# Order of the delta-rule state, the attention probabilities and the att-out product in a two-layer decoder step

## The chip, the cores and the metric

The kernel runs on one core of a Trainium2 chip. The metric is the device time of one execution in microseconds (us). The kernel before took 2722.7 us in the median of three runs (2721.51 to 2722.96). Engines are named as in the profile: PE is the matrix engine, DVE the vector engine, ACT the scalar (activation) engine, POOL GpSimd, SP the engine that starts most transfers.

## The reference, cut to what matters

Two decoder layers work on a prompt of 512 tokens and on eight sample tokens at once, with the same weights, all in float32. In each layer two things run side by side after the input projection. One is the gated delta rule over the prompt, in 8 chunks of 64 tokens for 4 heads. Each chunk needs the state that the one before left:

```python
def step(S, xs):
    qd_c, kd_c, val_c, kcd_c, attn_c, dl_c = xs
    v_new = val_c - jnp.einsum('bhck,bhkv->bhcv', kcd_c, S)
    o = jnp.einsum('bhck,bhkv->bhcv', qd_c, S) + jnp.einsum('bhij,bhjv->bhiv', attn_c, v_new)
    S = S * dl_c[..., None, None] + jnp.einsum('bhck,bhcv->bhkv', kd_c, v_new)
    return S, o
```

The other is differential attention of the prompt, 4 heads by 4 blocks of 128 queries, causal, with two softmax maps for each head:

```python
s1 = jnp.einsum('bqhd,bkhd->bhqk', q1, k1).astype(jnp.float32) * scale + bias
s2 = jnp.einsum('bqhd,bkhd->bhqk', q2, k2).astype(jnp.float32) * scale + bias
attn = jax.nn.softmax(s1, axis=-1) - lam * jax.nn.softmax(s2, axis=-1)
return jnp.einsum('bhqk,bkhv->bqhv', attn, v.astype(jnp.float32))
```

Before and after this stage stand large products (feed-forward, input and output projections), which take most of the time.

## The kernel before, in words

Each engine has its own program, written out by hand in program order, and runs it strictly in that order. An instruction waits on semaphores for what it needs. Nothing is scheduled by a planner: the order of the Python code is the order on the engine. The names in `track(...)` (for example `a_pe`, `d_dve`) list the steps of one engine in the order in which they raise its semaphore, so a list must follow the order of the code.

The stage that the change touches is a loop over 18 steps (`for i in range(NI + 2)`, NI = 16), once per layer. Step i works on attention item i, which is head i // 4 and query block q = i % 4; an item of block q has 128 (q + 1) keys, so 128, 256, 384 or 512 columns. Two steps make one chunk of the delta rule: an even step makes the new values, an odd one the new state. On each engine a step does, in this order:

- PE: the two score products of item i (`att_scores`, L974, it waits for the maxima of item i - 1); in steps 6, 10 and 14 the product of the probabilities with v for the head that is complete (`att_out`, L989, 8 passes); the turning (transposing) of the probabilities of item i - 2, q + 1 tiles (`att_tr`, issued at L715, it waits for the probabilities from DVE); in every fourth step the turning of two chunks' outputs (`scan_turn`, L715); the delta rule's new values (`scan_new`, L1003 and L1007, it waits for the state from DVE) in even steps or the state's increment (`scan_state`, L1017) in odd ones; in even steps the chunk's output (`scan_out`, L1032 and L1035); in every fourth step the turning of the next head's v (`att_tok`, L715); and 0 to 2 products of the sample tokens with cached values (`value`, L945).
- DVE: bias and row maxima of item i, written as raw scores into the buffer `sc[q % 2]` (`att_max`, L2032 and the negated maximum `nm` at L2035; it waits for the scores, and for the turning of item i - 2, since that frees the buffer); the scaling of item i - 1 into probabilities (`att_probs`, L2040 to L2045: reciprocal of the sums, times lambda, scale one map, add the other; it waits for the exponentials from ACT); then the delta rule's `scan_new` (values times beta, `vn`, L1680) in even steps, or in odd steps `scan_state`: the new state S from the decayed one Sd and PE's increment, and after a drain the next decayed state Sd (both L1680, a helper line).
- ACT: the copy of att-out, the copy of the turned probabilities (`aT`), the delta rule's copies, the exponentials of item i with their sums, and in the last steps the split of the next weights (`whi`) and of the normalised input (`Hh`), all at L1245.
- POOL: the ALiBi bias of heads 2 and 3 (`bias`, L1669), each started by the last maximum of head 0 or 1.

After step 17 PE makes the last att-out and a small product for the sample tokens, and goes on with the gate products (L667).

Of the kernel before, what the change touches and what calls it, by code (L numbers as in the profile page):

```python
# [141 lines left out]
def hybrid_trunk(nc, A, O):  # L142
    ctx = ExitStack()
    with ctx:
# [109 lines left out]
        S, Sd, vn = hr.sb("S", [P, 2, H, P]), hr.sb("Sd", [P, H, P]), hr.sb("vn", [P, 2, 2 * P])  # L254
# [40 lines left out]
        def sem(name):  # L295
            return ctx.enter_context(nc.semaphore(name))
# [37 lines left out]
        def track(name, steps, iters=1, bias=0):  # L334
            return Track(sem(name), steps.split(), iters, bias)
# [45 lines left out]
        NI = 4 * H  # L381

        def item(i):
            return f"{i // 4}{i % 4}"

        def stage(i, turned, tok, now, out):

            return ((f" {out}{(i - 6) // 4}" if i >= 6 and i % 4 == 2 else "") + (f" {turned}{item(i - 2)}" if i > 1 else "")
                    + (f" {tok}{i // 4}" if i < NI and i % 4 == 1 and i > 1 else "") + (f" {now}{item(i)}" if now and i < NI else ""))

        a_pe = track("a_pe", "vt0" + "".join((f" score{item(i)}" if i < NI else "") + stage(i, "at", "vt", "", "out") for i in range(NI + 2)) + " out3")
        a_dve = track("a_dve", " ".join((f"max{item(i)}" if i < NI else "") + (f" attn{item(i - 1)}" if i else "") for i in range(NI + 1)))
        a_act = track("a_act", "vt0" + "".join(stage(i, "at", "vt", "exp", "out") for i in range(NI + 2)) + " out3")
        a_pool = track("a_pool", " ".join(f"b{h}" for h in range(H)))
# [211 lines left out]
        def _(pe):  # L606
# [107 lines left out]
            def tr(out, in_, rows=P):  # L714
                return nc.tensor.transpose(out, in_, CC[0:rows, C_ID:C_ID + rows])  # L715
# [7 lines left out]
            for L in range(DEPTH):  # L723
# [242 lines left out]
                def att_scores(h, q):  # L966
                    n = (q + 1) * P
                    if h or q:
                        pe.wait_ge(a_dve.sem, a_dve.at(f"max{h}{q - 1}" if q else f"max{h - 1}3", L))
                    else:  # L970
                        pe.wait_ge(d_dve.sem, d_dve.at("kc0", L))
                    for m in range(2):
                        r = slice(HD * m, HD * (m + 1))
                        last = nc.tensor.matmul(ps[:, 4 + m, 0:n], U[r, U_Q + h, q * P:(q + 1) * P], U[r, U_K + h, 0:n],  # L974
                                                start=True, stop=True)
                    last.then_inc(a_pe.on(f"score{h}{q}", L), 1)

                def att_tr(h, q):
                    pe.wait_ge(a_dve.sem, a_dve.at(f"attn{h}{q}", L))
                    pe.wait_ge(a_act.sem, a_act.at(f"at{h}{q - 1}" if q else f"vt{h}", L))  # L980
                    for t in range(q + 1):
                        last = tr(ps[:, 6, t * P:(t + 1) * P], sc[:, q % 2, 0, t * P:(t + 1) * P])
                    last.then_inc(a_pe.on(f"at{h}{q}", L), 1)

                def att_out(h):
                    pe.wait_ge(a_act.sem, a_act.at(f"at{h}3", L))
                    pe.wait_ge(d_act.sem, d_act.at(f"o{h}", L))
                    for t in range(4):
                        last = nc.tensor.matmul(ps[:, 7, t * P:SEQ], vtok[:, h % 2, t * P:(t + 1) * P], aT[:, t, t * P:SEQ],  # L989
                                                start=t == 0, stop=t == 3)  # L990
                    last.then_inc(a_pe.on(f"out{h}", L), 1)
# [19 lines left out]
                def scan_state(n):  # L1011
                    pe.wait_ge(d_dve.sem, d_dve.at(f"vn{n}", L))
                    if n:
                        pe.wait_ge(d_act.sem, d_act.at(f"c{n - 1}", L))
                    for h in range(H):
                        b = part(h % 2)
                        last = nc.tensor.matmul(ps[:, 1 + h % 2, wide(0, h)], Kd[b, n // 2, wide(n % 2, h)], vn[b, n % 2, wide(0, h)],  # L1017
                                                start=True, stop=True)
                    last.then_inc(d_pe.on(f"ds{n}", L), 1)
# [18 lines left out]
                def scan_turn(p):  # L1038
                    pe.wait_ge(d_act.sem, d_act.at(f"c{2 * p + 1}", L))
                    if p:  # L1040
                        pe.wait_ge(a_act.sem, a_act.at(f"out{p - 1}", L))
                    else:
                        pe.wait_ge(q_dve.sem, q_dve.at("pz", L))
                    for t in range(4):
                        last = tr(ps[:, 7, t * P:(t + 1) * P], Vt[:, 0, t * P:(t + 1) * P])
                    last.then_inc(d_pe.on(f"o{p}", L), 1)
# [61 lines left out]
                for i in range(NI + 2):  # L1108
                    if i < NI:
                        att_scores(*divmod(i, 4))  # L1110
                    if i >= 6 and i % 4 == 2:
                        att_out((i - 6) // 4)
                    if i > 1:
                        att_tr(*divmod(i - 2, 4))
                    if i > 1 and i % 4 == 1:
                        scan_turn(i // 4 - 1)
                    if i < NI:
                        if i % 2:
                            scan_state(i // 2)
                        else:  # L1120
                            scan_new(i // 2)
                    if i > 1 and i % 2 == 0 and i <= NI:
                        scan_out(i // 2 - 1)
                    if i < NI:
                        if i > 1 and i % 4 == 1:
                            att_tok(i // 4)
                    for j in range(sum(VALUES[0:i]), sum(VALUES[0:i + 1])):
                        value(j)
# [27 lines left out]
                for t, (i, j) in enumerate(AB):  # L1156
                    n = B_GATE + 8 + i
# [518 lines left out]
        def _(dve):  # L1676
# [90 lines left out]
            for L in range(DEPTH):  # L1767
# [269 lines left out]
                def att_probs(h, q):  # L2037
                    n, j = (q + 1) * P, q % 2
                    dve.wait_ge(a_act.sem, a_act.at(f"exp{h}{q}", L))
                    V.reciprocal(rc[:, j, :], sm[:, j, :])  # L2040
                    dve.drain()
                    TT(rc[:, j, 1:2], rc[:, j, 1:2], nlam[:, :], ALU.mult)
                    V.tensor_scalar(sc[:, j, 0, 0:n], sc[:, j, 0, 0:n], rc[:, j, 0:1], None, ALU.mult)
                    dve.drain()
                    V.scalar_tensor_tensor(out=sc[:, j, 0, 0:n], in0=sc[:, j, 1, 0:n], scalar=rc[:, j, 1:2], in1=sc[:, j, 0, 0:n],  # L2045
                                           op0=ALU.mult, op1=ALU.add).then_inc(a_dve.on(f"attn{h}{q}", L), 1)

                def scan_new(n):
                    dve.wait_ge(d_pe.sem, d_pe.at(f"vn{n}", L))
                    b = beta[:, n // 2, 2 * (n % 2):2 * (n % 2) + 2]  # L2050
                    TT(vn[:, n % 2, :].rearrange("p (a c) -> p a c", a=2), ps[:, 0, 0:256].rearrange("p (a c) -> p a c", a=2), col4(b), ALU.mult
                       ).then_inc(d_dve.on(f"vn{n}", L), 1)

                def scan_state(n):
                    dve.wait_ge(d_pe.sem, d_pe.at(f"ds{n}", L))
                    ds = ps[:, 1:3, 0:256].rearrange("p r (a c) -> p r a c", a=2)
                    new = (Sfin[:, :, :] if n == 7 else S[:, (n + 1) % 2, :, :]).rearrange("p (r a) c -> p r a c", r=2)
                    sd = Sd[:, :, :].rearrange("p (r a) c -> p r a c", r=2)
                    if n:
                        last = TT(new, sd, ds, ALU.add)  # L2060
                    else:
                        last = V.tensor_copy(new, ds)
                    last.then_inc(d_dve.on(f"s{n}", L), 1)
                    if n < 7:
                        dve.drain()
                        TT(sd, new, dl[:, :, n + 1, :].unsqueeze(3).broadcast_to([P, 2, 2, P]), ALU.mult).then_inc(d_dve.on(f"sd{n}", L), 1)

                dve.drain()
# [63 lines left out]
                for i in range(NI + 1):  # L2132
                    if i < NI:
                        att_max(*divmod(i, 4))
                    if i:
                        att_probs(*divmod(i - 1, 4))
                    if i < NI:
                        if i % 2:
                            scan_state(i // 2)
                        else:  # L2140
                            scan_new(i // 2)

                dve.wait_ge(q_pe.sem, q_pe.at("v13", L))
                dve.wait_ge(split_done, L * NB + (B_GATE + FREE))
# [54 lines left out]
                for t, (i, j) in enumerate(AB):  # L2199
# [5 lines left out]
                    for q in range(2):  # L2205
                        x = sg[:, j, 2 * i + q, :]
                        last = TT(halves(x), pair(4 * (t % 2) + 2 * q), halves(x), ALU.mult)
                    last.then_inc(evac, 1)
                    if j:
                        dve.drain()  # L2210
                        x = sg[:, 0, 2 * i:2 * i + 2, :]
# [190 lines left out]
```

## Time and profile before

| what | value |
|---|---|
| median of 3 runs | 2722.7 us (2721.51 to 2722.96) |
| the profiled execution's own time | 2721.72 us |
| span of the profiled execution | 2719.9 us |
| PE busy | 2680.1 us (99%) |
| DVE busy | 1353.6 us (50%) |
| ACT busy | 1028.4 us (38%) |
| POOL busy | 241.5 us (9%) |
| PE in the chain that ended last | 94% of the span |
| the stage of the change, layer 0 | 647.68 to 728.02 us of the span |
| the stage of the change, layer 1 | 1990.50 to 2071.00 us of the span |

The span is the time between the first and the last instruction of the one execution that the hardware profiler took; its own time is 1.8 us longer and 1.0 us under the median of the runs. The stage of the change is given from its first score product, to the first gate product in layer 0 and to the end of PE's last small product in layer 1. It makes up about 160 us of the span, and PE is not idle long in any one place of it. A matmul's end is modelled, and overlaps the next one's start by some 0.07 us.

### The profile page before, as it was taken

The numbers are of one execution on the slowest core, as the hardware profiler recorded it, in microseconds if no ns is written. First come the engines' busy times: TensorE is split into PE (matmuls) and PEld (weight loads), VectorE is DVE, ScalarE is ACT, GpSimd is POOL, SyncE is SP. The second block draws the span as 40 slices with busy tenths as digits, with TensorE's granted clock in tenths as the row PEclk, the third lists the DMA queues.
The fourth block names the chain that finished last, engine by engine and source line by source line (L and its number), as shares of the span: only waits on it lengthen the run. The fifth ranks groups of instructions, "written<-read, shape, count | busy, mean of one in ns | idle before, by whom it ended". The sixth has DMA issues, their size and how long they took to land.

```text
span 2719.9 us, 56484 instructions
## 1 busy us (share of the span) xinstructions
PE 2680.1 (99%) x23860; PEld 2546.1 (94%) x23860; DVE 1353.6 (50%) x1708; ACT 1028.4 (38%) x1184; POOL 241.5 (9%) x150
## 2 busy tenths in 40 slices
PE   8999999999999999999999999999999999999997
PEld 8999999976699999999999999999757999999997
DVE  5333338565666533333653333467466755333336
ACT  5333223423653433332343332333246624333223
POOL 0111000331000011100001100012310000111000
PEclk9999999999999999999999999999999999999999
DMA  4222232178422222222322222322873222222221
GB/s 151 90 92 78 96 129 94 66 246 276 144 93 91 88 90 89 87 85 90 109 93 91 90 73 95 124 91 87 282 258 119 79 94 93 93 93 78 85 100 63
DMA packets 119535, 303.81 MB, mean 112 GB/s; under 512 B 14946, under 2 KB 25186, under 8 KB 118882
## 3 DMA queue, kind: packets, MB, share of 16 engines
q1 hardware_dynamic: 119394, 301.79, 32.4%
q8 instruction: 106, 1.74, 0.3%
q14 instruction: 35, 0.29, 0.0%
HBM read 290.30 MB, written 11.44 MB: 111 GB/s over the span
## 4 chain that ended last, share of the span: by engine, by line
PE 94%; DVE 3%; DVEq 1%; ACT 1%; issue 0%; DMA 0%; SPq 0%; ACTq 0%; POOLq 0%
PE ps L619 70%; PE ps L667 13%; PE ps L834 2%; PE ps L926 1%; PE ps L974 1%; PE ps L989 1%; PE ps L715 1%; PE ps L720 1%; PE ps L1143 1%; PE ps L945 1%; DVEq L1820 0%; PE ps L1003 0%; PE ps L1035 0%; DVE sc L2032 0%; PE ps L1007 0%
## 5 line engine op out<-in xcount | busy, mean ns | idle before, releaser
L619 PE MATMUL ps<-Hh,whi 128*128 128x260 f32 x3440 | 692.5, 283 | 11.7 <-DVE Hl L1746 10.1
L1245 ACT ACTIVATE whi<-raw 128x2048 fp32r<-128x2048 f32 (+2 forms) x225 | 396.0, 1760 | 780.6 <-PE ps L619 670.9
L619 PE MATMUL ps<-Hl,whi 128*128 128x260 f32 x3440 | 690.7, 282 | 0.0
L619 PE MATMUL ps<-Hh,wlo 128*128 128x260 f32 x3440 | 689.6, 282 | 0.0
L1680 DVE TENSOR_TENSOR wlo<-raw,whi 128x2048 fp32r<-128x2048 f32 (+2 forms) x213 | 444.2, 2086 | 296.2 <-ACT whi L1245 296.0
L619 PEld LDWEIGHTS ps<-Hh,whi 128*128 128x128 f32 x3440 | 528.6, 188 | 12.8 <-issue 11.1
L619 PEld LDWEIGHTS ps<-Hl,whi 128*128 128x128 f32 x3440 | 530.9, 189 | 0.0
L619 PEld LDWEIGHTS ps<-Hh,wlo 128*128 128x128 f32 x3440 | 529.9, 188 | 0.0
L1245 ACT ACT_TABLE_LOAD x163 | 209.1, 1283 | 305.5 <-PE ps L619 233.4
L1680 DVE TENSOR_TENSOR ta<-ps,R 128x520 f32<-128x520 f32 x88 | 61.6, 700 | 475.8 <-PE ps L619 474.6
L619 PE MATMUL ps<-Gh,whi 128*128 128x260 f32 x1408 | 283.7, 283 | 0.0
L619 PE MATMUL ps<-Gh,wlo 128*128 128x260 f32 x1408 | 283.4, 282 | 0.0
L619 PE MATMUL ps<-Gl,whi 128*128 128x260 f32 x1408 | 282.7, 282 | 0.0
L1621 POOL TENSOR_TENSOR Gl<-tb,Gh 128x520 f32 x88 | 115.4, 1312 | 1595.8 <-ACT Gh L1245 1595.8
L619 PEld LDWEIGHTS ps<-Gl,whi 128*128 128x128 f32 x1408 | 217.2, 188 | 0.0
L619 PEld LDWEIGHTS ps<-Gh,whi 128*128 128x128 f32 x1408 | 216.7, 188 | 0.0
L619 PEld LDWEIGHTS ps<-Gh,wlo 128*128 128x128 f32 x1408 | 216.7, 188 | 0.0
L667 PE MATMUL ps<-Hh,whi 128*128 128x260 f32 x1024 | 212.8, 289 | 0.3 <-DVE U L1680 0.3
L667 PE MATMUL ps<-Hh,wlo 128*128 128x260 f32 x1024 | 206.2, 283 | 0.0
L667 PE MATMUL ps<-Hl,whi 128*128 128x260 f32 x1024 | 206.0, 283 | 0.0
L667 PEld LDWEIGHTS ps<-Hh,whi 128*128 128x128 f32 x1024 | 159.7, 189 | 4.5 <-issue 2.9
L667 PEld LDWEIGHTS ps<-Hh,wlo 128*128 128x128 f32 x1024 | 157.8, 188 | 0.0
(288 smaller groups left out, 2900.6 us busy)
## 6 DMA issues: line engine op xcount, KB each, us to landing
raw<-in_ffn_up SPq DMA_DIRECT2D x176, 512.0 KB, 4.3
raw<-in_ffn_down SPq DMA_DIRECT2D x128, 352.0 KB, 3.2
kb<-in_cache_k SPq DMA_DIRECT2D x128, 256.0 KB, 3.9
kb<-in_cache_v SPq DMA_DIRECT2D x128, 256.0 KB, 3.9
raw<-in_w_in SPq DMA_DIRECT2D x56, 512.0 KB, 4.4
raw<-in_w_gate SPq DMA_DIRECT2D x32, 512.0 KB, 4.7
raw<-in_w_ab SPq DMA_DIRECT2D x16, 512.0 KB, 4.2
raw<-in_w_o SPq DMA_DIRECT2D x16, 512.0 KB, 4.2
```

The source lines that it names most:

```text
L619: last = nc.tensor.matmul(ps[:, bank + 2 * m + c, 0:HT], w, x[:, k0 + k, c * HT:(c + 1) * HT], start=starts and k == 0 and n == 0, stop=st ...
L667: last = nc.tensor.matmul(ps[:, 2 * m + c, 0:HT], w, x[:, k, c * HT:(c + 1) * HT], start=k == 0 and t == 0, stop=k == KD - 1 and t == 2)
L715: return nc.tensor.transpose(out, in_, CC[0:rows, C_ID:C_ID + rows])
L720: return nc.tensor.matmul(out, in_, CC[0:rows, C_ID:C_ID + rows], start=True, stop=True)
L834: last = nc.tensor.matmul(ps[part(h % 2), bank, cell(x, h)], lhs[part(h % 2), cell(x, h)], rhs(part(h % 2), cell(x, h)), start=x == 0 and ...
L926: last = nc.tensor.matmul(ps[32 * h:32 * h + 32, 6, :].rearrange("p (g k) -> p g k", g=4), qz[:, s * P + 32 * h:s * P + 32 * h + 32], kb[t ...
L945: last = nc.tensor.matmul(ps[32 * g:32 * g + 32, 3, :], Pz[:, 4 * half + g, 32 * s:32 * s + 32], kb[j % 4][:, g, :], start=j == 0, stop=j ...
L974: last = nc.tensor.matmul(ps[:, 4 + m, 0:n], U[r, U_Q + h, q * P:(q + 1) * P], U[r, U_K + h, 0:n], start=True, stop=True)
L989: last = nc.tensor.matmul(ps[:, 7, t * P:SEQ], vtok[:, h % 2, t * P:(t + 1) * P], aT[:, t, t * P:SEQ], start=t == 0, stop=t == 3)
L1245: return nc.scalar.activation(out, in_, func, **kw)
L1621: nc.gpsimd.tensor_tensor(col(Gl, 2 * i + p), tb[:, p, :], col(Gh, 2 * i + p).bitcast(F32), ALU.subtract).then_inc(gl_done, 1)
L1680: return V.tensor_tensor(out, a_, b_, op)
```

## The change

It alters the order of work in two places and no arithmetic. On PE, in steps 6, 10 and 14, the turning of item i - 2 comes ahead of `att_out` (and stays where it was in the other steps, which have no `att_out`). On DVE, `scan_new` and `scan_state` move ahead of `att_probs`, directly behind the maxima; the second half of `scan_state`, which makes the decayed state Sd, becomes `scan_decay` and comes last in the step, without the drain that stood ahead of it. ACT, POOL and SP keep their order.

```diff
@@ track of PE @@
-        a_pe = track("a_pe", "vt0" + "".join((f" score{item(i)}" if i < NI else "") + stage(i, "at", "vt", "", "out") for i in range(NI + 2)) + " out3")
+        a_pe = track("a_pe", "vt0" + "".join((f" score{item(i)}" if i < NI else "") + (f" at{item(i - 2)}" if i > 1 else "")
+                                             + (f" out{(i - 6) // 4}" if i >= 6 and i % 4 == 2 else "")
+                                             + (f" vt{i // 4}" if i < NI and i % 4 == 1 and i > 1 else "") for i in range(NI + 2)) + " out3")
@@ PE, the loop @@
                     if i < NI:
                         att_scores(*divmod(i, 4))
+                    if i > 1:
+                        att_tr(*divmod(i - 2, 4))
                     if i >= 6 and i % 4 == 2:
                         att_out((i - 6) // 4)
-                    if i > 1:
-                        att_tr(*divmod(i - 2, 4))
                     if i > 1 and i % 4 == 1:
                         scan_turn(i // 4 - 1)
@@ DVE, scan_state @@
                     last.then_inc(d_dve.on(f"s{n}", L), 1)
+
+                def scan_decay(n):
                     if n < 7:
-                        dve.drain()
+                        new, sd = (x.rearrange("p (r a) c -> p r a c", r=2) for x in (S[:, (n + 1) % 2, :, :], Sd[:, :, :]))
                         TT(sd, new, dl[:, :, n + 1, :].unsqueeze(3).broadcast_to([P, 2, 2, P]), ALU.mult).then_inc(d_dve.on(f"sd{n}", L), 1)
@@ DVE, the loop @@
                     if i < NI:
                         att_max(*divmod(i, 4))
-                    if i:
-                        att_probs(*divmod(i - 1, 4))
-                    if i < NI:
                         if i % 2:
                             scan_state(i // 2)
                         else:
                             scan_new(i // 2)
+                    if i:
+                        att_probs(*divmod(i - 1, 4))
+                    if i < NI and i % 2:
+                        scan_decay(i // 2)
```

In the changed kernel the lines from the new PE track on have numbers that are larger by 2, or by 4 behind `scan_decay`. DVE in step 3 of a layer (the form of steps 7, 11 and 15 too) stands so before: maxima and `nm` of item 3, the scaling of item 2 (`rc`, then `sc`), then S and Sd.

```order
L2032 ISA sc,mx<-bias_140,ps 128x512
L2032 ISA mx 128x1
L2032 ISA sc,mx<-bias_140,ps 128x512
L2032 ISA mx 128x1
L2035 TENSOR_SCALAR nm<-mx 128x2
L2040 RECIPROCAL rc<-sm 128x2
L1680 TENSOR_TENSOR rc<-rc,nlam 128x1
L2043 TENSOR_SCALAR sc<-sc,rc 128x384
L2045 SCALAR_TENSOR_TENSOR sc<-sc,rc 128x384
L1680 TENSOR_TENSOR S<-Sd,ps 128x512
L1680 TENSOR_TENSOR Sd<-S,dl 128x512
```

The same step on DVE in the changed kernel:

```order
L2034 ISA sc,mx<-bias_140,ps 128x512
L2034 ISA mx 128x1
L2034 ISA sc,mx<-bias_140,ps 128x512
L2034 ISA mx 128x1
L2037 TENSOR_SCALAR nm<-mx 128x2
L1682 TENSOR_TENSOR S<-Sd,ps 128x512
L2042 RECIPROCAL rc<-sm 128x2
L1682 TENSOR_TENSOR rc<-rc,nlam 128x1
L2045 TENSOR_SCALAR sc<-sc,rc 128x384
L2047 SCALAR_TENSOR_TENSOR sc<-sc,rc 128x384
L1682 TENSOR_TENSOR Sd<-S,dl 128x512
```

The state S stands ahead of the four instructions of the scaling, and Sd behind them. PE around step 6 before: the increment of step 5 (`vn,Kd`), the turning of v (`CC,U`), the scores of item 6, att-out of head 0, the turning of item 4 (`CC,sc`), and the first products of `scan_new`.

```order
L1017 MATMUL ps<-vn,Kd 128x128 x4
L715 MATMUL ps<-CC,U 128x128 x4
L974 MATMUL ps<-U 128x384 x2
L989 MATMUL ps<-aT,vtok 128x512
L989 MATMUL ps<-aT,vtok 128x384
L989 MATMUL ps<-aT,vtok 128x256
L989 MATMUL ps<-aT,vtok 128x128
L715 MATMUL ps<-CC,sc 128x128
L1003 MATMUL ps<-Vt,Ui 64x128 x2
```

The same place on PE in the changed kernel:

```order
L1019 MATMUL ps<-vn,Kd 128x128 x4
L717 MATMUL ps<-CC,U 128x128 x4
L976 MATMUL ps<-U 128x384 x2
L717 MATMUL ps<-CC,sc 128x128
L991 MATMUL ps<-aT,vtok 128x512
L991 MATMUL ps<-aT,vtok 128x384
L991 MATMUL ps<-aT,vtok 128x256
L991 MATMUL ps<-aT,vtok 128x128
L1005 MATMUL ps<-Vt,Ui 64x128 x2
```

The one tile of item 4 is turned ahead of the four products of att-out instead of behind them.

## Rows read from the trace of the kernel before

**Rows 1.** The page: busy us, share, instructions by engine.

```profile
PE 2680.1 (99%) x23860; PEld 2546.1 (94%) x23860; DVE 1353.6 (50%) x1708; ACT 1028.4 (38%) x1184; POOL 241.5 (9%) x150
```

**Rows 2.** The stage of both layers: busy us (x), PE clock, DMA, GB/s.

```profile
647.68:728.02 80.34, 75.34 (x605) 38.18 (x605) 53.53 (x176) 40.80 (x110) 4.60 (x3) 0.98 0.61 200
1990.50:2071.00 80.50, 76.71 (x617) 39.39 (x616) 53.64 (x177) 40.80 (x109) 5.87 (x4) 0.98 0.60 200
```

**Rows 3.** PE waits, whole span: releaser: us, times, longest.

```profile
PE ps L715 <- DVE sc L2045: 5.2, 8, 1.4
PE ps L989 <- ACT U L1245: 3.0, 2, 2.2
```

**Rows 4.** PE timeline, steps 7, 8: start us, us, instruction, count, idle before.

```profile
677.89 0.44 PE L715 MATMUL ps<-CC,sc 128*128 128x128 f32 x2
678.26 0.71 PE L1017 MATMUL ps<-vn,Kd 64*128 64x128 f32 x8
...
680.76 0.49 PE L974 MATMUL ps<-U 64*128 64x128 f32 x4
681.77 0.55 PE L715 MATMUL ps<-CC,sc 128*128 128x128 f32 x3 [0.52 <-DVE sc L2045]
682.37 0.43 PE L1003 MATMUL ps<-Vt,Ui 64*64 64x128 f32 x4
```

**Rows 5.** Timeline of DVE, step 7, the same columns.

```profile
678.48 0.69 DVE L2032 CUSTOM_DVE_ANT_0 sc<-bias,ps 128x512 f32<-128x512 f32 x1 [2.47 <-PE ps L715]
...
679.86 0.17 DVE L2035 TENSOR_SCALAR nm<-mx 128x2 f32<-128x2 f32 x1
679.94 0.16 DVE L2040 RECIPROCAL rc<-sm 128x2 f32<-128x2 f32 x1
...
680.25 0.78 DVE L2043 TENSOR_SCALAR sc<-sc,rc 128x384 f32<-128x384 f32 x1
681.10 0.62 DVE L2045 SCALAR_TENSOR_TENSOR sc<-sc,rc 128x384 f32<-128x384 f32 x1
681.63 0.68 DVE L1680 TENSOR_TENSOR S<-Sd,ps 128x512 f32<-128x512 f32 x1
```

**Rows 6.** Timeline of DVE, step 11: the same scaling of 384 columns.

```profile
699.55 0.42 DVE L2043 TENSOR_SCALAR sc<-sc,rc 128x384 f32<-128x384 f32 x1
```

**Rows 7.** Timeline of POOL in step 7.

```profile
680.12 1.56 POOL L1669 TENSOR_SCALAR bias<-CM,CC 128x512 f32<-128x512 f32 x1 [17.74 <-DVE nm L2035]
```

**Rows 8.** Timeline of POOL ahead of the stage.

```profile
581.26 1.27 POOL L1638 TENSOR_TENSOR NTl<-NT,CM 128x512 f32<-128x512 f32 x1 [16.65 <-DVE NT L1680]
```

**Rows 9.** Timeline of DVE at the same moment.

```profile
581.30 1.79 DVE L1680 TENSOR_TENSOR U<-U,Eb 128x512 f32<-128x512 f32 x1
```

**Rows 10.** Timeline of PE, steps 9 and 10.

```profile
687.81 0.72 PE L1017 MATMUL ps<-vn,Kd 64*128 64x128 f32 x8
...
689.04 0.92 PE L974 MATMUL ps<-U 64*128 64x384 f32 x4
689.89 2.42 PE L989 MATMUL ps<-aT,vtok 128*128 128x512 f32 x8
692.15 0.27 PE L715 MATMUL ps<-CC,sc 128*128 128x128 f32 x1
```

**Rows 11.** Timeline of DVE, step 9, the scaling of item 8.

```profile
688.51 0.16 DVE L2040 RECIPROCAL rc<-sm 128x2 f32<-128x2 f32 x1
...
689.18 0.35 DVE L2045 SCALAR_TENSOR_TENSOR sc<-sc,rc 128x128 f32<-128x128 f32 x1
```

**Rows 12.** Timeline of DVE, step 12, the scaling of item 11.

```profile
702.60 0.16 DVE L2040 RECIPROCAL rc<-sm 128x2 f32<-128x2 f32 x1
...
703.47 0.75 DVE L2045 SCALAR_TENSOR_TENSOR sc<-sc,rc 128x512 f32<-128x512 f32 x1
```

**Rows 13.** Timeline of PE, steps 12 and 13.

```profile
702.41 0.44 PE L1007 MATMUL ps<-S,U 128*64 128x128 f32 x4
...
704.73 0.66 PE L715 MATMUL ps<-CC,sc 128*128 128x128 f32 x4
```

## The prediction, made before the changed kernel ran

> **What bounds the kernel now.** I read the page first, then the waits of PE, then the timelines of PE and DVE in the stage of the change. The page shows PE busy for 99% of the span [rows 1]: whatever does not change PE's idle time or its own work leaves the time as it is. The change adds and removes no PE instruction, so the question is only where PE waits, and how long. The stage takes 80.3 and 80.5 us in the two layers, with PE busy 75.3 and 76.7 us and DVE 53.5 and 53.6 [rows 2]. A few matmul records are missing, so I don't take the differences for idle time; the list of waits is surer. In the whole span PE waits for the probabilities eight times, 5.2 us together (four times a layer, the longest 1.4), and for the delta rule's output ahead of the last att-out, 3.0 us in two places [rows 3]. That is all that the change could win, if it won everything.
>
> The timelines show how the wait for probabilities comes about. In step 7 PE turns item 5 at 677.89 and can go on, for 2.9 us, with the state's increment, cached values and the next scores [rows 4]. On DVE the maxima of item 7, its longest, start only when the turning at 677.89 is done (678.48). Behind them come the scaling of item 6, which ends at 681.72 (681.10 + 0.62), and the new state, 681.63 to 682.31 [rows 5]. PE asks for item 6 some 0.5 us before it is there: it starts at 681.77 after 0.52 us of idle time. The chain through this place is turning, maxima, scaling, turning; the new state stands behind it. It is late by little: the three turned tiles end at 682.32 and the next product starts at 682.37, whereas two tiles that nothing held back (677.89 + 0.44 = 678.33) overlapped the next product, at 678.26, by 0.07. So PE waits some 0.12 us more for S.
>
> **The new state ahead of the scaling (steps 3, 7, 11, 15).** The state takes 0.68 us on DVE; back to back instructions there overlap by about 0.07 (`nm` 679.86 + 0.17, next at 679.94), so it pushes the scaling back by 0.61. PE waits for nothing else at that moment, so the wait grows by 0.61, less the 0.12 for S, which will be ready in time: 0.49 a place. What hides none of it: PE has run out of other work already.
>
> In two of these four places a part comes back. The first scaling of 384 columns took 0.78 us in step 7 [rows 5], but 0.42 in step 11 [rows 6]. In step 7 POOL started a bias at 680.12, 0.13 us ahead of it [rows 7]; in step 11 there is none. POOL is started by `nm`, which does not move, while the scaling will come 0.61 later, at 680.86. The rows bound what happens then: nothing is lost (a gain of 0.36 against before), the same 0.36 is lost again, or DVE is held to the end of POOL's row at 681.68, 0.82 us. The instruction that follows it, with two inputs from SBUF, ran in 0.62 from 681.10, still inside POOL's row, and the scaling itself was done at 681.03: whatever held DVE was over by 680.61 (681.03 - 0.42). I take no loss: 0.61 - 0.12 - 0.36 = 0.13 in steps 3 and 7, and 0.49 in steps 11 and 15.
>
> On such a collision the Trainium skill has a rule (SBUF — State Buffer, section "Who interferes with whom"): the port pair that DVE and GpSimd share is a lock, held for a whole instruction, and the other engine fully blocks. One pair of rows agrees: a DVE product of two SBUF operands that started 0.04 us behind a POOL instruction took 1.79 us, where 512 columns in step 7 took 0.68; it was held for 1.1 us, nearly to the end of POOL's row at 582.53 [rows 5, 8, 9]. The collision in step 7 does not: by the rule the scaling would have waited until 681.68, and it was done at 681.03 [rows 5, 7]. By the rule every one of the four places would cost 0.82 us more than I take; that is the worse half of the first rival below.
>
> **Turning ahead of att-out (steps 6, 10, 14).** Today PE runs att-out of head 1 at 689.89 for 2.26 us and turns item 8 behind it, at 692.15 [rows 10]; by then the probabilities are long there (689.18 + 0.35 = 689.53) [rows 11]. In the new order PE wants them at 689.89, 0.36 us after they are ready today. But on DVE the new state now stands ahead of that scaling too, and it needs PE's increment, which ends at 688.53 (687.81 + 0.72). DVE starts some 0.15 us after a PE end (678.33 to 678.48) [rows 4, 5]: the state at 688.68, the scaling at 688.68 + 0.61 = 689.29. Today it lasts from 688.51 to 689.53, 1.02 us, so it ends at 690.31, and PE starts 0.05 later (681.72 to 681.77), at 690.36: a new wait of 0.47 in place of none. Queued behind it on PE are att-out, the new values, the chunk's output and the sample's values, and all of them shift by it. Without the new order on PE the same delay would have been covered by att-out. Three places a layer: 1.41.
>
> What the earlier turning gives is a free buffer for the maxima of the step, about 1.8 us sooner (2.26 - 0.47). Nobody waits for these maxima: the next scores on PE stand behind att-out, the new values, the output and a group of cached values. I cost it at nothing.
>
> **Values ahead of the scaling (even steps).** DVE now waits for PE's new values before it scales. In steps 4 and 8 PE then has the chunk's output, cached values and a score product to do before it asks for the probabilities, and covers it. Step 12 has no cached values. There PE's new values end at 702.85 (702.41 + 0.44), DVE makes `vn` at 703.00, an estimated 0.4 us (half the columns of the state's 0.68), and scales at 703.4. Today that lasts from 702.60 to 704.22, 1.62 us [rows 12], so the end is 705.0, and PE wants it at 704.73 [rows 13]: 0.3 us, once a layer.
>
> **Small ones.** In step 1 the state goes ahead of the first scaling as well; PE is behind by then with cached values, and I take 0.2 of the possible 0 to 0.6 a layer. The drain that goes and the decayed state that moves to the end cost nothing: the maxima that follow wait for PE's turning, not for DVE. The wait ahead of the last att-out comes from the same chain (turning of item 14, last output, ACT), shifts with it, and keeps its 3.0 us.
>
> **The sum.** Per layer: steps 3 and 7, 2 x 0.13 = 0.26; steps 11 and 15, 2 x 0.49 = 0.98; steps 6, 10 and 14, 1.41; step 12 to 13, 0.3; step 1, 0.2. Together 3.15, for two layers 6.3 us. Behind the stage PE is the bound again, so it all arrives at the end. Against the profiled execution's 2721.7 us this gives 2728.0; that execution lies 1.0 us under the median of 2722.7, so in medians 2729.0.
>
> **The rivals.**
>
> - The collision with POOL stays: as today, 0.36 in four places (two a layer), +1.4, giving 2730.4; or to the end of POOL's row, 4 x 0.82 = 3.3, giving 2732.3. For it: both instructions still overlap by their rows. Against it: the end of the hold at 680.61.
> - The new wait ahead of att-out does not come, because DVE gets the increment earlier than 0.15 us after PE's end, or because the ends on PE are modelled too late. Then the two terms with a PE end in them (1.41 and 0.3 a layer) fall away in whole or in part: 6.3 - 3.4 = 2.9, giving 2725.6. For it: 0.47 is the difference of modelled times. Against it: it would need half a microsecond at three places with the same rows.
> - Faster: the maxima that start 1.8 us sooner in steps 6, 10 and 14 pull the chain of the following step forward, so that the four waits of each layer vanish: 2722.7 - 5.2 = 2717.5. It would decide if the maxima of steps 7, 11 and 15 waited for DVE. Against it: DVE stood idle for 2.47 us ahead of them and was released by PE's turning [rows 5], and PE's work up to that turning is the same.
> - The change doesn't get what it names: the state is ready 1.7 us earlier (it starts at 679.94 instead of 681.63), but only 0.12 us of PE's time hung on it. This is in my sum, as the 0.12 a place.
>
> **How the numbers follow.** My forecast, 6.3 us with about 1.5 to either side (a dozen places, each uncertain by 0.1), has a chance of 0.52; POOL's collision 0.20; the missing wait, 0 to +5.4 us, 0.24; faster 0.04. What a measurement of this kernel can tell from no change is about 0.2%, 5.4 us. Of my own case some four fifths lie above that, 0.42, and the collision whole: slower 0.62; the rest of mine and the missing wait: same 0.34; faster 0.04. For 8 times in 10 the range goes from 2724.5, which leaves out the lower part of the third case and the fourth, to 2732.0, which leaves out the worst of the second.
>
> **What would show it.** In the profile after, PE's waits for the probabilities should number 7 to 9 a layer, not 4, and come to about 12 us, not 5.2 (what PE waited for S is then counted there); the turning ahead of att-out should carry an idle time of 0.4 to 0.5 in steps 6, 10 and 14; the wait in step 16 should grow from 1.4 to 2.0. The scaling of 384 columns in steps 3 and 7 should take 0.42. I am wrong if the turning ahead of att-out shows no idle time, or if the waits of steps 4, 8, 12 and 16 shrink.

## The result, and the profile after

The changed kernel takes 2726.7 us in the median of 17 runs (2724.6 to 2730.1), against 2722.4 us for the kernel before, also of 17. The ratio is 1.0016, with an interval from 1.001 to 1.0023: slower by 4.3 us, in an interval from 2.7 to 6.3. A second series of 11 runs gave 1.0015 (1.0006 to 1.0024). The forecast was slower by 6.3 us, with a range from 2724.5 to 2732.0. So the sign and the place were right and the size was two thirds of the forecast; at 0.16% it also lies under the 0.2% above which I had put 0.62 of my chance, in the part to which I had given 0.34.

First the waits of PE over the whole span after the change (releaser: us in total, times, longest), the answer to [rows 3]:

```profile
PE ps L717 <- DVE sc L2047: 11.1, 16, 2.0
PE ps L991 <- ACT U L1247: 4.4, 2, 2.2
```

PE now waits for the probabilities 16 times instead of 8, and 5.9 us longer. The second row is not 1.4 us dearer in truth: in layer 1 before, PE's clock was low just there (last section), it came later to att-out, and waited 0.85 us for it instead of 2.18; att-out itself started no sooner for that. The stage by itself answers to [rows 2] (stretch: us, busy us of PE, PE's weight load, DVE, ACT and POOL with their instructions, PE clock, DMA share, GB/s):

```profile
646.83:728.34 81.51, 73.67 (x606) 37.52 (x605) 53.04 (x176) 40.93 (x110) 4.67 (x3) 1.00 0.59 197
1992.00:2073.49 81.49, 73.67 (x605) 37.51 (x605) 53.10 (x176) 40.92 (x110) 4.67 (x3) 1.00 0.59 197
```

Both layers are alike, as they should be if only the order decides. The two rows of [rows 2] can't be set beside them as they stand. Layer 0 before lost time to a low clock between its first score and step 4 (last section). The row of layer 1 before begins 1.26 us ahead of that layer's first score product (1991.76) and ends behind its first gate product (2070.92): the stage there took 79.16 us and not the 80.5 of the forecast, and 81.49 after. The forecast's sum does not use the 80.5.

The two ends of the stage, which the account below uses: first score product and turning of step 4 in layer 1 before, turning of step 16 and first gate product in layer 0 before, and the same four places in layer 1 after.

```profile
1991.76 0.49 PE L974 MATMUL ps<-U 64*128 64x128 f32 x4
...
2005.11 0.55 PE L715 MATMUL ps<-CC,sc 128*128 128x128 f32 x3 [0.52 <-DVE sc L2045]
```

```profile
717.65 0.55 PE L715 MATMUL ps<-CC,sc 128*128 128x128 f32 x3 [1.43 <-DVE sc L2045]
...
728.02 0.48 PE L667 MATMUL ps<-Hh,whi 128*128 128x260 f32 x2
```

```profile
1992.00 0.49 PE L976 MATMUL ps<-U 64*128 64x128 f32 x4
...
2005.84 0.55 PE L717 MATMUL ps<-CC,sc 128*128 128x128 f32 x3 [0.75 <-DVE sc L2047]
...
2063.23 0.55 PE L717 MATMUL ps<-CC,sc 128*128 128x128 f32 x3 [2.03 <-DVE sc L2047]
...
2073.49 0.48 PE L669 MATMUL ps<-Hh,whi 128*128 128x260 f32 x2
```

PE in steps 7 and 8 after the change, the place of [rows 4] (start us, us, instruction, count, idle before):

```profile
676.30 0.44 PE L717 MATMUL ps<-CC,sc 128*128 128x128 f32 x2
676.67 0.71 PE L1019 MATMUL ps<-vn,Kd 64*128 64x128 f32 x8
...
679.17 0.49 PE L976 MATMUL ps<-U 64*128 64x128 f32 x4
680.41 0.55 PE L717 MATMUL ps<-CC,sc 128*128 128x128 f32 x3 [0.75 <-DVE sc L2047]
680.89 0.44 PE L1005 MATMUL ps<-Vt,Ui 64*64 64x128 f32 x4
```

and DVE in step 7, the place of [rows 5], with POOL's bias under it, the place of [rows 7]:

```profile
676.89 0.69 DVE L2034 CUSTOM_DVE_ANT_0 sc<-bias,ps 128x512 f32<-128x512 f32 x1 [2.29 <-PE ps L717]
...
678.27 0.17 DVE L2037 TENSOR_SCALAR nm<-mx 128x2 f32<-128x2 f32 x1
678.34 0.68 DVE L1682 TENSOR_TENSOR S<-Sd,ps 128x512 f32<-128x512 f32 x1
678.94 0.16 DVE L2042 RECIPROCAL rc<-sm 128x2 f32<-128x2 f32 x1
...
679.25 0.41 DVE L2045 TENSOR_SCALAR sc<-sc,rc 128x384 f32<-128x384 f32 x1
679.74 0.62 DVE L2047 SCALAR_TENSOR_TENSOR sc<-sc,rc 128x384 f32<-128x384 f32 x1
```

```profile
678.53 1.60 POOL L1671 TENSOR_SCALAR bias<-CM,CC 128x512 f32<-128x512 f32 x1 [18.14 <-DVE nm L2037]
```

The state S stands between `nm` and the reciprocal and takes 0.60 us of the chain (678.34 to 678.94). The scaling of 384 columns takes 0.41 instead of 0.78, although it starts 0.72 us after POOL's row began and ends inside it. The wait goes from 0.52 to 0.75, and the product behind the turning follows after 0.48 us instead of 0.60, since S is there. These are the three terms of the forecast for this place, 0.61 - 0.36 - 0.12, and they sum to 0.11 instead of 0.13.

The place of [rows 10], steps 9 and 10 on PE, and of [rows 11], DVE in step 9:

```profile
686.33 0.71 PE L1019 MATMUL ps<-vn,Kd 64*128 64x128 f32 x8
...
687.56 0.92 PE L976 MATMUL ps<-U 64*128 64x384 f32 x4
688.77 0.33 PE L717 MATMUL ps<-CC,sc 128*128 128x128 f32 x1 [0.30 <-DVE sc L2047]
688.94 2.33 PE L991 MATMUL ps<-aT,vtok 128*128 128x512 f32 x8
```

```profile
687.09 0.69 DVE L1682 TENSOR_TENSOR S<-Sd,ps 128x512 f32<-128x512 f32 x1
687.70 0.16 DVE L2042 RECIPROCAL rc<-sm 128x2 f32<-128x2 f32 x1
...
688.36 0.35 DVE L2047 SCALAR_TENSOR_TENSOR sc<-sc,rc 128x128 f32<-128x128 f32 x1
```

The new wait ahead of att-out is there. In [rows 10] att-out came 0.85 us after the score product; that slot is at 688.41 here, and the turning starts at 688.77, 0.36 late, where I had said 0.47. The idle time in its row is 0.30, under the 0.4 to 0.5 that I had named as the sign. The state starts at 687.09, 0.05 us after the increment's end (686.33 + 0.71 = 687.04), not the 0.15 I had carried over from the maxima behind a turning. The last of the waits, in step 16, grew from 1.43 to 2.03 (layer 0):

```profile
718.08 0.55 PE L717 MATMUL ps<-CC,sc 128*128 128x128 f32 x3 [2.03 <-DVE sc L2047]
```

### The profile page after: what moved, and what is told of

Same layout as the page of the kernel before. It is cut to its first block, busy times and chain, and to the rows that moved or that the text cites. A ratio compares the mean times of both kernels' runs of the same rounds, so it can differ in the third digit from the quotient of the medians.

```text
span 2722.9 us, 56470 instructions
## 1 busy us (share of the span) xinstructions
PE 2676.6 (98%) x23860; PEld 2543.9 (93%) x23860; DVE 1353.2 (50%) x1708; ACT 1028.5 (38%) x1184; POOL 241.6 (9%) x150
## 4 chain that ended last, share of the span: by engine, by line
PE 93%; DVE 3%; DVEq 1%; ACT 1%; issue 0%; DMA 0%; SPq 0%; POOLq 0%; ACTq 0%
PE ps L621 70%; PE ps L669 13%; PE ps L836 2%; PE ps L928 1%; PE ps L991 1%; PE ps L717 1%; DVE sc L2034 1%; PE ps L722 1%; PE ps L1145 1%; DVEq L1822 0%; PE ps L976 0%; PE ps L947 0%; PE ps L1005 0%; PE ps L1009 0%; PE ps L1037 0%
```

## The experiments

Times of whole runs spread by some 0.1%, so beside each ratio I use a finer measure from the traces: the stretches between the turnings of 384 columns (steps 4, 8, 12, 16), in us. In all six kernels the two layers agree within 0.02; layer 0 is given. PE's granted clock did not fall within these stretches in any of the six profiles. The last column is the ratio to the kernel before, run beside it, with its interval: 17 runs of the changed kernel, 11 of each of the four below it.

```
kernel                       4 to 8   8 to 12  12 to 16   sum     ratio
before                       19.30    18.94    16.94      55.18   1
changed                      19.73    19.74    17.93      57.40   1.0016 [1.001, 1.0023]
DVE's order alone            19.41    19.41    17.60      56.42   1.0012 [1.0003, 1.0021]
PE's order alone             19.29    18.94    16.93      55.16   0.9996 [0.9987, 1.0005]
changed, state put back      19.29    18.93    17.11      55.33   0.9999 [0.9990, 1.0008]
before, POOL one step later  18.94    18.93    16.95      54.82   0.9991 [0.9982, 1.0000]
```

**DVE's order alone.** The changed kernel with PE's old track and old order in the loop.

```diff
-                    if i > 1:
-                        att_tr(*divmod(i - 2, 4))
                     if i >= 6 and i % 4 == 2:
                         att_out((i - 6) // 4)
+                    if i > 1:
+                        att_tr(*divmod(i - 2, 4))
```

> Only DVE's new order (state ahead of the scaling, values ahead of the scaling, decayed state last); PE as before. My theory: the state's 0.6 us lengthens the chain turning - maxima - scaling - turning by itself, so the waits of steps 4, 8, 12 and 16 read 0.75, 0.75, 0.75 and 2.0 us as in the changed kernel, the turnings of steps 6, 10 and 14 show no wait, and the stage in layer 1 (first score to first gate product; 79.2 us before, 81.5 with the whole change) takes about 80.7; time +3 us against before (ratio 1.0011). Rival 1, PE's order is what costs: the waits of steps 4, 8, 12, 16 as before, stage 79.2, ratio 1.000. Rival 2, both costs need each other: the same 1.000.

Measured: waits of 0.75, 0.75, 0.75 and 2.0 as expected, 0.37 at the turning of item 0, none at the turnings of steps 6, 10 and 14. PE around steps 8 and 10:

```profile
683.24 0.55 PE L715 MATMUL ps<-CC,sc 128*128 128x128 f32 x3 [0.75 <-DVE sc L2045]
...
691.24 2.42 PE L989 MATMUL ps<-aT,vtok 128*128 128x512 f32 x8
693.50 0.27 PE L715 MATMUL ps<-CC,sc 128*128 128x128 f32 x1
```

So DVE's order costs by itself, 1.24 us a layer in these three stretches; neither rival holds. Of the 1.24, 0.17 is the values' (the run with the state put back, below) and the rest the state's. What is left up to the changed kernel, 57.40 - 56.42 = 0.98, or 0.32 to 0.33 in each stretch, is what PE's order adds.

**PE's order alone.** The kernel before with PE's new track and order.

> Only PE's new order (turning ahead of att-out in steps 6, 10, 14); DVE as before. My theory: without the state ahead of it the scaling is ready 0.36 us before PE asks, so the three turnings show no wait, the maxima of these steps start about 2 us sooner and nobody gains by it: four waits as before (0.52, 0.52, 0.16, 1.43), stage in layer 1 79.2 us, ratio 1.000. Rival 1, the order on PE costs by itself: waits of about 0.3 in steps 6, 10, 14, stage 80.2, ratio 1.0007. Rival 2, the earlier maxima pull the next step: waits of steps 8, 12 and 16 shrink, stage under 78.5, ratio 0.9995 or less.

Measured: no wait at the three turnings, and nothing gained.

```profile
689.22 0.32 PE L717 MATMUL ps<-CC,sc 128*128 128x128 f32 x1
689.38 2.36 PE L991 MATMUL ps<-aT,vtok 128*128 128x512 f32 x8
```

Against the rival that the earlier maxima pull the next step forward: 18.94 both times. With the run above this shows that the 0.32 belongs to the two edits together. The next run, which keeps PE's order and has no wait there, shows which part of DVE's order it is: the state ahead of the scaling makes the probabilities late, and only the turning ahead of att-out asks for them that early.

**The state put back.** The changed kernel with the state behind the scaling again; values ahead of it, and PE's new order, stay.

```diff
-                        if i % 2:
-                            scan_state(i // 2)
-                        else:
+                        if i % 2 == 0:
                             scan_new(i // 2)
                     if i:
                         att_probs(*divmod(i - 1, 4))
                     if i < NI and i % 2:
+                        scan_state(i // 2)
+                        if i < 15:
+                            dve.drain()
                         scan_decay(i // 2)
```

> The changed kernel with the state put back behind the scaling (odd steps: maxima, scaling, state, drain, decayed state); the values stay ahead of the scaling in even steps, and PE keeps the new order. My theory: the state's place is what costs; waits of steps 4, 8, 12, 16 return to 0.52, 0.52, 0.16, 1.43, none in steps 6, 10, 14, only 0.2 stays at the turning of step 13; stage in layer 1 79.4 us, ratio 1.0001 to 1.0002. Rival, the values ahead of the scaling or PE's order are the cost: stage 80.2 or more, ratio 1.0007 or more.

Measured: all as before, except 0.17 more in the stretch from step 12 to step 16, where the values ahead of the scaling delay the turning of item 11, and no wait at the turnings of steps 6, 10 and 14. The score product in front of it starts at 701.07 and the turning only at 701.88, where 0.64 us lay between the two before:

```profile
701.07 0.70 PE L976 MATMUL ps<-U 64*128 64x256 f32 x4
701.88 0.66 PE L717 MATMUL ps<-CC,sc 128*128 128x128 f32 x4
```

**POOL one step later**, in the kernel before.

```diff
-                        pool.wait_ge(a_dve.sem, a_dve.at(f"max{h - 2}3", L))
+                        pool.wait_ge(a_dve.sem, a_dve.at(f"attn{h - 2}3", L))
```

> The kernel before, with POOL's biases of heads 2 and 3 started by the last probabilities of heads 0 and 1 instead of their last maxima, one step later. My theory: the 0.78 us of the 384-column scaling in steps 3 and 7 comes from POOL; it reads 0.42 in all four places, the waits of steps 4 and 8 fall from 0.52 to 0.16 as in step 12, 0.36 each in four places, stage in layer 1 78.4 us, ratio 0.9995. Rival, another cause: 0.78 and 0.52 stay, stage 79.2, ratio 1.000. If POOL only meets another instruction of DVE, that one is longer by 0.4 and the gain is gone or less.

Measured: DVE's scaling in step 7 and PE's turning in step 8:

```profile
679.94 0.41 DVE L2043 TENSOR_SCALAR sc<-sc,rc 128x384 f32<-128x384 f32 x1
```

```profile
681.11 0.55 PE L715 MATMUL ps<-CC,sc 128*128 128x128 f32 x3 [0.15 <-DVE sc L2045]
```

The stretch from step 4 to step 8 is 0.36 shorter, which is 0.78 - 0.41 within 0.01. So the 0.78 came from POOL, and the change escaped it by accident: it starts the scaling 0.6 us later behind `nm`, when the hold is over.

**More work for PE in the gap.** The changed kernel, and the kernel before, with two products of cached values moved by a step.

```diff
-        VALUES = (1, 1, 1, 2, 1, 0, 1, 2, 1, 0, 1, 2, 0, 0, 0, 1, 1, 1)
+        VALUES = (1, 1, 1, 3, 0, 0, 1, 3, 0, 0, 1, 2, 0, 0, 0, 1, 1, 1)
```

> The changed kernel with one product of cached values (0.99 us of PE work) moved from step 4 to step 3 and from step 8 to step 7, so that PE has it to do while DVE makes maxima, state and scaling. My theory: the state ahead of the scaling costs only because PE has run out of work; with 0.99 us more of it the waits of 0.75 at steps 4 and 8 vanish, and the following turning of 512 columns (steps 5 and 9) gets a wait of at most 0.3; 0.75 less in four places, ratio to the kernel before 1.0005 to 1.0008 instead of 1.0016. Rival 1, PE then waits for the cached values instead (their load is started only four products ahead): step 3's or 7's third product starts late and the gain is under 0.3 a place, ratio 1.0012 or more.

> The kernel before with the same move of two products of cached values. My theory: waits of 0.52 at steps 4 and 8 vanish, and since the state then ends 0.12 later than today's turning, 0.6 is gained in each of four places: ratio 0.9991. Rival: the cached values are not there in time, waits move to them, ratio 0.9997 or more.

Measured: ratios 1.0011 (1.0002 to 1.0020) and 0.9995 (0.9986 to 1.0004). The waits at steps 4 and 8 are gone in both, so the state ahead of the scaling makes PE wait there only because PE has run out of work. The changed kernel's other costs stay: from step 4 to step 8 it takes 18.95 us in layer 0, the kernel before with the same move 18.46, and the 0.49 lies at the turning ahead of att-out (0.32) and at the turning of step 5. And in step 3 the moved product comes before its data, in the changed kernel's layer 0 so:

```profile
662.15 1.07 PE L947 MATMUL ps<-kb,Pz 128*32 128x512 f32 x8 [1.38 <-DMA kb<-in_cache_v]
```

In layer 1 of the changed kernel it did not wait: PE's clock was low at the start of that stage, and PE came to the product later. In the kernel before it waited 1.27 and 0.73 us. At step 8 the move works; behind it the turning of step 9 of the changed kernel comes 0.18 us late in layer 0, and waits 0.43 in layer 1, more than the 0.3 expected, where DVE's scaling began 0.23 late for no reason that the profile shows. The rival was right for step 3 and the theory, but for the 0.43, for step 7; both ratios lie between the two.

**The wait ahead of the last att-out**, in the kernel before: the five splits of the normalised input on ACT go behind the copies that att-out waits for.

```diff
                         hi(L, B_GATE, 0, 26)
-                        for m in range(3, 6):
-                            normal(m)
-                    else:
-                        normal(6)
-                        normal(7)
                 act.wait_ge(q_pe.sem, q_pe.at("v15", L))
                 A_(Osb[:, :], ps[:, 3, :], ACT.Copy).then_inc(q_act.on("os", L), 1)
+                for m in range(3, 8):
+                    normal(m)
                 att_out(H - 1)
```

> The kernel before with ACT's five splits of the normalised input (0.62 us each) behind the copies for the last att-out, instead of three of them ahead. Theory: the wait ahead of the last att-out (2.18 us in layer 0) is ACT's work between the last output of the delta rule and that copy, and 1.85 us of it are these splits: the last att-out starts 1.8 us earlier counted from the turning of step 16 (7.3 us before, 5.5 then), the gate products 1.8 earlier too, ratio 0.9986 to 0.9990. Rival: DVE's lower halves come too late for the first gate products, and PE waits there; the ratio stays over 0.9995.

Measured: ratio 0.9982 (0.9973 to 0.9991), a little more than expected, with the expected 0.9986 to 0.9990 inside the interval. ACT at the end of the stage in layer 1, and PE's att-out with the wait that is left:

```profile
2059.52 1.90 ACT L1245 ACTIVATE whi<-raw 128x2048 fp32r<-128x2048 f32 x1
2061.32 0.59 ACT L1245 ACTIVATE aT<-ps 128x512 f32<-128x512 f32 x1
2061.80 0.60 ACT L1245 ACTIVATE U<-ps 128x512 f32<-128x512 f32 x1
2062.28 0.61 ACT L1245 ACTIVATE Osb<-ps 128x512 f32<-128x512 f32 x1
2062.77 3.19 ACT L1245 ACTIVATE Hh<-X,par 128x520 fp32r<-128x520 f32 x5
```

```profile
2062.54 2.39 PE L989 MATMUL ps<-aT,vtok 128*128 128x512 f32 x8 [0.33 <-ACT U L1245]
```

Att-out starts 5.48 us after the turning of step 16 (2057.06) instead of 7.3, and the gate products start 1.85 earlier with it. In layer 0 of this profile PE's granted clock fell behind step 16 (0.50 from 718 to 720 us), and att-out started 6.66 us after that turning, with no wait ahead of it; there the gate products came 0.64 earlier.

**All three together**, first with both moved products, then with the one of step 8 alone (`VALUES = (1, 1, 1, 2, 1, 0, 1, 3, 0, 0, ...)`):

> The kernel before with three edits that take waits away: the biases of POOL started one step later, the two products of cached values moved, and the splits on ACT moved. Theory: they add, up to the overlap of the first two: 0.6 x 4 and 1.8 x 2, 6 us less, ratio 0.9978. Rival: a later bound (DVE's halves, cached values) takes it back, ratio 0.9990 or more.

> As the kernel with the three edits, but only the product of cached values of step 8 is moved (to step 7), since the one moved to step 3 waited 0.8 to 1.1 us for its load. Theory: no wait for cached values any more, 0.16 left at the turnings of steps 4 and 12, none at step 8, 0.3 at most ahead of the last att-out: 0.36 + 0.6 + 1.85 us a layer less than the kernel before, 5.6 in all, ratio 0.9979. Rival: what PE gains in the stage it gives back at the first gate products; ratio 0.9982 or more, no better than the move on ACT alone.

Measured: 0.9981 (0.9972 to 0.9990) with both; the product of step 3 waits 0.8 and 1.1 us, which takes the gain back. With one: 2715.9 us, ratio 0.9977 (0.9968 to 0.9986), better than both kernels; no wait for cached values, and these waits of PE are left in the span:

```profile
PE ps L715 <- DVE sc L2042: 3.5, 6, 1.4
...
PE ps L989 <- ACT U L1245: 0.7, 2, 0.3
```

The sum of its expectation was 5.6 us, the medians differ by 6.5. The intervals of the last kernels overlap, so that this one beats the move on ACT alone is likely and not shown by the times. The traces show it where they can be compared: in layer 1, where the clock fell in neither profile, first score to first gate product takes 75.86 us here (1987.84 to 2063.70) and 77.05 with the move on ACT alone (1988.53 to 2065.58).

**The changed kernel again.**

> The changed kernel once more, on the same chip as the run beside it. Theory: the same waits as in its first profile (0.37, 0.75, 0.29, 0.75, 0.29, 0.75, 0.29, 2.03 us in each layer), since all of them come from the order of work; from the turning of step 4 to that of step 16 57.4 us in both layers, ratio 1.0016 within its interval. Rival: the 0.3 ahead of att-out comes and goes with the phase of the transfers, and some are missing.

Measured: ratio 1.0015, the same eight waits in both layers within 0.01 us, and 57.42 us from step 4 to step 16 in layer 0, 57.40 in layer 1.

## Why the prediction came out right, and 2 us too high

- **What bounds it: right.** The time moved with PE's waits in this stage. From the turning of step 4 to that of step 16 a layer is 2.22 us longer in the changed kernel, in both layers. Ahead of that, first score to step 4 took 13.35 us before (layer 1) and 13.84 after, +0.49 (the runs with DVE's order alone and with the state put back took 13.84 and 13.35, so this too is the state's); behind it, turning of step 16 to the first gate product, 10.37 us before (layer 0) and 10.26 after, -0.11. Together 2.60 a layer, 5.2 us, inside the interval of 2.7 to 6.3. The missing drain and the later place of Sd were not tried by themselves; the terms measured below add up to the 2.60 within 0.05 without them.
- **The state ahead of the scaling: right in mechanism and size.** 0.11 instead of 0.13 at step 8 and 0.47 instead of 0.49 at step 12 (DVE's order alone, 8 to 12), and the wait of step 16 grew by 0.60 instead of 0.61. The run with DVE's order alone and the one with the state put back show it as the cause.
- **POOL: right.** The scaling took 0.41 in the place where it had taken 0.78; the run with POOL moved shows that POOL was the cause. The first rival, the collision that stays, did not happen. By the Trainium skill's rule (SBUF — State Buffer, section "Who interferes with whom") the scaling should have waited for the end of POOL's instruction. The traces do not agree, as far as POOL's rows can be trusted: in [rows 5, 7] it was held for 0.36 us and done before POOL's row ended, and here it ran inside POOL's row and was not held. The rows of POOL's instructions are rough, so what is shown here is only that the hold ended at most 0.72 us after the row's start.
- **Turning ahead of att-out: right in mechanism, the term mis-sized.** I had 0.47 in each of three places; the traces show 0.32. Some 0.10 of the difference is the 0.15 us from the end on PE to the start on DVE, which was 0.05 here (behind a product, not behind a turning: last section); the rest is that one turned tile ahead of att-out holds PE for 0.17 us and had held it for 0.20 behind it. This was the second rival in small: it lay a third of the way to a missing wait.
- **Values ahead of the scaling: right place, mis-sized.** 0.17 instead of 0.3 (state put back, step 12 to 16). Some 0.10 of it is the same 0.05 instead of 0.15 us, from the end of the values on PE to the start of `vn`; and `vn` held up the scaling by 0.34 us (699.87 to 700.21), not by the 0.4 of my estimate.
- **Step 1: 0.2 taken, 0.26 measured**, the 0.49 ahead of step 4 less the 0.23 by which that step's wait grew (0.52 to 0.75).
- **The earlier maxima gave nothing: right**, shown by PE's order alone, 55.16 against 55.18.
- The two mis-sized terms make 3 x 0.15 + 0.13 = 0.58 a layer, 1.2 us in all; less 0.1 for step 1 that is the 1.1 us between the forecast's 6.3 and the traces' 5.2. The other 0.9 us lies between 5.2 and the 4.3 of the medians, and is inside the interval; no run shows where it lies. So the 6.3 was also too high by more than the 1.5 that I had given it to either side if the medians are taken, and not if the traces are.

## What to carry to other kernels

When the profile names a chain in which an engine waits (turning, maxima, scaling, turning), nothing may be put into that chain for the sake of a result that waits behind it by a tenth of a microsecond; ask first how long anyone waits for what is made earlier. Asking earlier for a result, as by the turning ahead of att-out, is free only as long as the result keeps its slack: two edits that are each harmless or small can cost more together. And the longest single wait of this stage was elsewhere: work that nobody needed yet stood ahead of two copies on ACT, and moving it gave about as much as the whole change had cost (4.2 us in the medians, against 4.3).

## What the runs showed of the hardware that I had not expected

- PE's granted clock fell at the start of the stage in some layers and not in others, with the same program. In layer 0 of the kernel before, PE was busy throughout and its granted clock was 0.50, the lower of its two levels (1.2 GHz), for 2 us (stretch: us, busy us, clock, DMA share, GB/s):

```profile
644.00:648.00 4.00, 4.00 (x39) 3.46 (x37) 2.26 (x5) 0.60 (x1) 1.95 (x2) 1.00 0.13 40
648.00:650.00 2.00, 2.00 (x20) 0.57 (x16) 1.31 (x8) 0.72 (x4) 1.16 (x1) 0.73 0.99 291
650.00:652.00 2.00, 2.00 (x14) 1.45 (x12) 0.36 (x3) 0.16 (x2) 0.00 (x0) 0.50 0.61 174
```

  Before it fell, PE had been busy for all of the 4 us that the first row shows, at a granted clock of 1.00. The stretch from the first score to step 4 took 13.35 us in layer 1 and 14.79 in layer 0, so this fall was worth 1.4 us, a third of what the change cost. In layer 1 it came at the end of the stage instead, behind the wait of 1.43 us in step 16, where it shortened the wait that followed by 1.33 us and cost 0.3 in the end:

```profile
2062.00:2064.00 2.00, 2.00 (x14) 0.47 (x12) 0.36 (x1) 1.28 (x2) 0.00 (x0) 0.51 0.35 102
```

  This is most of why the two profiled spans differ by 3.0 us and not by 5.2.
- The time from a PE end to a DVE start depends on what PE did, not on how long DVE had been idle. Behind a turning it was 0.15 us (676.30 + 0.44 to 676.89, and the same in [rows 4, 5]), behind a product 0.04, though DVE had waited for 2.25 us there (`scan_new` in step 6 of the changed kernel, PE and DVE). Nor is it the instruction on DVE: the maxima of step 1, the same instruction as behind the turnings, started 0.05 us behind a score product (kernel before, layer 1: 1993.77 + 0.70 on PE, 1994.52 on DVE). The two rows:

```profile
672.56 0.44 PE L1009 MATMUL ps<-S,U 128*64 128x128 f32 x4
```

```profile
673.04 0.42 DVE L1682 TENSOR_TENSOR vn<-ps,beta 128x256 f32<-128x256 f32 x1 [2.25 <-PE ps L1009]
```

  The ends on PE are modelled, so this may be the model's and not the chip's; for a forecast it comes to the same.
